# Moving head 0's decay and the weight preparation in a two-layer backbone's gated linear attention

## The chip, the cores and the metric

The kernel runs on one core of a Trainium2 chip. The metric is the device time of one execution in microseconds. The core has five engines that run their own instruction queues and wait for one another by semaphores: PE (TensorE, the matmuls), ACT (ScalarE), DVE (VectorE), POOL (GpSimd) and SP (SyncE, which here issues the loads).

## The reference

Two layers process 256 tokens `x` and, beside them, 256 context tokens `xc`. Each layer has a feed-forward part, a mixer and a second feed-forward part. The second layer computes queries and outputs for `x` alone, so most tiles there have 256 columns instead of 512. The change touches the mixer:

```python
def gla_log_decay(lowrank, w, b):
    logit = (lowrank @ w + b).astype(jnp.float32)
    return (jax.nn.log_sigmoid(logit) / GLA_GATE_TEMP).reshape(B, T, GLA_HEADS, GLA_KEY_DIM)

def step(s, inp):                      # gated linear attention, both directions in time
    qc, kc, vc, gc = inp
    b = jnp.cumsum(gc, axis=1)
    o_inter = jnp.einsum('bchd,bhde->bche', qc * jnp.exp(b), s)
    decay = jnp.exp(jnp.where(causal, b[:, :, None] - b[:, None, :], -jnp.inf))
    a = jnp.einsum('bijhd,bjhd->bhij', qc[:, :, None] * decay, kc)
    ...
    s_new = jnp.exp(b_last)[..., None] * s + jnp.einsum('bchd,bche->bhde', kc * jnp.exp(b_last[:, None] - b), vc)

def gla_output(o, r, w):
    return rmsnorm(o, w).reshape(B, T, GLA_V_W) * jax.nn.silu(r)

def merge_branches(y_attn, y_gla, gate_a, gate_g, w_ba, w_bg, w_out):
    return (jax.nn.sigmoid(gate_a) * (y_attn @ w_ba) + jax.nn.sigmoid(gate_g) * (y_gla @ w_bg)) @ w_out
```

The linear attention has 4 heads with keys of 128 and values of 256 columns. Everything is float32.

## The kernel before

**Precision by splitting.** A float32 product is computed as three fast products. Each operand is split into a high half (rounded) and a low half (the remainder), and `mm3` issues high by high, high by low and low by high (lines 1363 to 1365). The activations are kept split (`hH`, `hL`).

**Units of weights.** Weights arrive in "units" of 1024 by 256, numbered in the order of use. SP loads unit n into `raw[n % 2]`. ACT's `prep(n)` writes the high half in two casts (line 556), each of 128 by 1024; it waits for the load and for `half_done`, which says that PE has finished unit n-2. DVE's `prep(n)` subtracts to get the low half in two instructions (line 900), each waiting for its cast. PE waits for `lo_ready`. So every unit passes through ACT and DVE ahead of PE, and the place of `prep` in these two queues decides when PE may start it.

**Order.** Nothing is scheduled by a planner: the order on each engine is the order of the code. In a layer the mixer runs attention, then `gla(l)`, `branch_g(l)` and `out_proj(l)`.

**Start of `gla(l)`.** PE computes a short unit (the low-rank gate inputs), then for heads 0 and 1 the key projection and the query projection (`unit_cols`, two units of two tiles, copied by ACT into `gkq`, line 862). Between these two it computes the gate's logits of head 0 (`logits`, line 1700). ACT also turns the attention gates into sigmoids there (`sigmoids`, line 725), with a table load ahead.

**The decay of a head.** From the logits ACT takes |x|, exp and ln (`decay`, lines 747 to 751), DVE the minimum, the difference and eight running sums (`decay_min`, `decay_sums`, lines 1179 to 1192). That gives `b2` and releases POOL.

**A head** (`gla_head`). PE computes the value projection of the head (`unit_rows`, four blocks), and between its blocks the diagonal (line 1726), the transposes of the weighted keys, called hats here (line 1736), and the first levels. The causal matrix of a block is built from a diagonal and seven levels. A level goes round four engines: POOL takes differences of `b2` (lines 522 to 525), ACT the exponential (`level_exp`, line 777), DVE the product with keys and queries (`level_prod`, line 1230), PE the matmuls (line 1747), and DVE copies the result under a mask into `mrow` (`keep`, line 1211). PE issues level i only after `keep(i-1)`. Later levels stand at fixed places between the matmuls of two further units. In layer 0 the value projection ends ahead of level 2, in layer 1 ahead of level 1. POOL's differences for level i wait for PE's level i-2, since two buffers alternate.

**End of a head.** ACT applies Silu to the last unit's tiles (line 833, with a table load of its own ahead), PE transposes the normalized output (`turn`, line 1709), and DVE multiplies them. `branch_g` follows the fourth head: three tiles over the first six of eight row groups, then, after `yg_ready`, the rest.

Of the kernel before, what the change touches and what calls it, by code (L numbers as in the profile page):

```python
# [15 lines left out]
LN_EXP = "natural_log_exp_and_others"  # L16
# [74 lines left out]
def hybrid_backbone(nc, a, out):  # L91

    ctx = ExitStack()
    with ctx:
# [440 lines left out]
        def _(act):  # L535
# [183 lines left out]
            def sigmoids(l, first, raw_copies):  # L719

                T = qtokens(l)
                nc.scalar.preload_act_table(ACT.Sigmoid)
                act.wait_ge(raw_copies, KT * (l + 1))
                for i in range(4):
                    nc.scalar.activation(gate[:, 2 * i:2 * i + 2, 0:T], gate[:, 2 * i:2 * i + 2, 0:T], ACT.Sigmoid).then_inc(sig_done, 1)
# [27 lines left out]
            def gla_head(l, h, n):  # L753

                q, T = GH * l + h, qtokens(l)
                nb, c = T // P, 9 * (GH * l + h)
                pr = h % 2

                def yg_high(g):

                    for e in range(2):
                        act.wait_ge(yg_f, 2 * (GH * l + g) + e + 1)
                        nc.scalar.copy(actH[:, 2 * g + e, 0:T], sgr[:, g % 2, e, 0:T]).then_inc(yg_hi, 1)

                prep(n + 1)

                act.wait_ge(b_ready, q + 1)
                bv = b2[:].rearrange("p d (n m) -> p d n m", m=P)
                if q:
                    act.wait_ge(st_step, 6 * q)  # L770
                nc.scalar.activation(dec[:, 0, :], bv[:, 0, :, P - 1], ACT.Exp, scale=1.0 / TEMP)
                nc.scalar.activation(dec[:, 1, :], bv[:, 1, :, 0], ACT.Exp, scale=1.0 / TEMP)

                def level_exp(i):

                    act.wait_ge(lv_diff, 8 * q + i + 1)
                    nc.scalar.activation(dq[:, i % 2, :, 0:T], dq[:, i % 2, :, 0:T], ACT.Exp, scale=1.0 / TEMP).then_inc(lv_exp, 1)  # L777

                def gate_g(j):

                    if h < 2:
                        return
                    t = 4 * (h - 2) + j
                    act.wait_ge(half_done, 2 * (n + 1) + j + 1)
                    act.wait_ge(br_done, 2 * KT * l + t + 1)
                    nc.scalar.copy(gate[:, t, 0:T], PS[:, 2 + j % 2, 0:T]).then_inc(gg_raw, 1)

                act.wait_ge(lv_diff, 8 * q + 1)
                nc.scalar.activation(dq[:, 0, :, :], dq[:, 0, :, :], ACT.Exp, scale=1.0 / TEMP).then_inc(lv_exp, 1)
                act.wait_ge(diag_mm, q + 1)  # L790
                if q:
                    act.wait_ge(o_done, q)
                nc.scalar.activation(A[:, 0:T], PS[:, 5, 0:T], ACT.Copy, scale=2.0).then_inc(diag_ready, 1)
                level_exp(1)
                act.wait_ge(lv_mm, 8 * q + 1)
                nc.scalar.copy(khn[:], PS[:, 6:8, :]).then_inc(kh_ready, 1)
                level_exp(2)
                level_exp(3)
                act.wait_ge(half_done, 2 * (n + 1))
                nc.scalar.copy(gvn[:], PS[:, 0:2, :].rearrange("p a (b c) -> p (a b) c", c=DV)).then_inc(v_gla, 1)  # L800
                prep(n + 2)
                level_exp(4)
                gate_g(0)
                level_exp(5)
                level_exp(6)
                gate_g(1)
                prep(n + 3)
                level_exp(7)
                act.wait_ge(lv_mm, 8 * q + 7)
                nc.scalar.activation(dq[:, 0, :, 0:T], b2[:, :, 0:T], ACT.Exp, scale=1.0 / TEMP).then_inc(lv_exp, 1)  # L810
                gate_g(2)
                gate_g(3)
                prep(n + 4)
                if h == 1:
                    yg_high(0)

                act.wait_ge(o_done, q + 1)
                for b in range(nb):
                    nc.scalar.activation(khn[:, b // 2, b % 2 * DV:b % 2 * DV + DV], PS[:, 6 + b // 2, b % 2 * DV:b % 2 * DV + DV],
                                         ACT.Square, accum_out=small[:, 32 + b:33 + b]).then_inc(o_sq, 1)  # L820
                oq = o_sq_base(l, h) + nb
                act.wait_ge(o_sq, oq)
                nc.scalar.activation(small[:, 36:36 + nb], small[:, 32:32 + nb], ACT.Ln, bias=epsc[:, 0:1], scale=1.0 / DV).then_inc(o_ln, 1)
                act.wait_ge(o_ln, q + 1)
                nc.scalar.activation(small[:, 40:40 + nb], small[:, 36:36 + nb], ACT.Exp, scale=-0.5).then_inc(o_rs, 1)
                if h < GH - 1:
                    decay(l, h + 1)

                nc.scalar.preload_act_table(ACT.Silu)
                act.wait_ge(half_done, 2 * (n + 4))  # L830
                if q > 1:
                    act.wait_ge(yg_ready, q - 1)
                nc.scalar.activation(sgr[:, pr, :, 0:T], PS[:, 2:4, 0:T], ACT.Silu).then_inc(r_ready, 1)
                if h < GH - 1:
                    nc.scalar.preload_act_table_set(LN_EXP)
                else:
                    prep(n + 5)
                if h:
                    yg_high(h)

# [2 lines left out]

            def gla(l):
                n = START[("gla_proj", l)]
                prep(n + 1)
                sigmoids(l, 0, ga_raw)
                act.wait_ge(half_done, 2 * (n + 1))
                nc.scalar.copy(lrT[:], PS[0:32, 2, :]).then_inc(lr_ready, 1)
                u = n + 1  # L850
                for pr in range(2):
                    for z in range(2):
                        T = T2 if z == 0 else qtokens(l)
                        if z and not pr:
                            nc.scalar.preload_act_table_set(LN_EXP)
                            decay(l, 0)
                        prep(u + 1)
                        act.wait_ge(half_done, 2 * (u + 1))
                        if 2 * l + pr:
                            act.wait_ge(lv_prod, 9 * (GH * l + 2 * pr))  # L860
                            act.wait_ge(diag_mm, GH * l + 2 * pr)
                        nc.scalar.activation(gkq[:, :, z, 0:T], PS[:, 2 * z:2 * z + 2, 0:T], ACT.Copy,
                                             scale=1.0 if z == 0 else SCALE).then_inc(kq_ready, 1)
                        u += 1
                    for h in (2 * pr, 2 * pr + 1):
                        gla_head(l, h, u)
                        u += 4
# [25 lines left out]
        def _(dve):  # L893
# [301 lines left out]
            def gla_head(l, h, n):  # L1195
                q, T = GH * l + h, qtokens(l)
                nb, c = T // P, 9 * (GH * l + h)
                pr = h % 2
                prep(n + 1)

                dve.wait_ge(lv_exp, c + 1)
# [49 lines left out]
                dve.wait_ge(diag_ready, q + 1)  # L1251
                level_prod(2)
                keep(1)
                level_prod(3)
                keep(2)
                prep(n + 2)
                level_prod(4)
                keep(3)
                branch_a(0)
# [48 lines left out]
            def gla(l):  # L1308
                n = START[("gla_proj", l)]
                prep(n + 1)  # L1310
                u = n + 1
                for pr in range(2):
                    for z in range(2):
                        if z and not pr:
                            decay_min(l, 0)
                            decay_sums(l, 0)
                        prep(u + 1)
                        u += 1
                    for h in (2 * pr, 2 * pr + 1):
                        gla_head(l, h, u)  # L1320
                        u += 4
# [36 lines left out]
        def _(pe):  # L1358
# [322 lines left out]
            def branch_g(l):  # L1681
                T = qtokens(l)
                n = START[("branch_g", l)]
                pe.wait_ge(st_step, 6 * GH * (l + 1))
                pe.wait_ge(yg_ready, GH * (l + 1) - 1)
                for t in range(3):
                    if t == 2:
                        pe.wait_ge(r_ready, GH * (l + 1))
                    tile_cols(n + t // 2, t % 2, t, actH, actL, T, 0, KT - 2)
                pe.wait_ge(yg_ready, GH * (l + 1))  # L1690
                for t in range(3):
                    tile_cols(n + t // 2, t % 2, t, actH, actL, T, KT - 2, KT)
                for t in range(3, KT):
                    tile_cols(n + t // 2, t % 2, t, actH, actL, T)
# [208 lines left out]
```

## Time and profile before

| | |
|---|---|
| median of 3 runs | 2396.47 us (2394.41 to 2397.44) |
| profiled execution | 2396.47 us |
| its span | 2394.6 us |
| PE busy | 2295.2 us, 96% |
| DVE busy | 1368.7 us, 57% |
| ACT busy | 886.2 us, 37% |
| POOL busy | 180.9 us, 8% |

The span in 40 equal slices, each digit the busy share in tenths; PEclk is the granted clock of PE in tenths of full speed:

```profile
PE   6999999998999999999999999999999989999998
...
DVE  4778722466466464476652277785146646566554
ACT  3322212454544354332222142222135535554442
POOL 0000000000133340000000000000000033230000
PEclk8999999999999999999999999999999999999999
```

POOL's two islands are the two linear attentions: slices 11 to 15 are layer 0, slices 33 to 36 layer 1. The chain that ended last runs through PE for 85% of the span, through DVE for 7% and through ACT for 3%. Matmuls are pipelined: two rows of PE in the timeline overlap, and what counts is the distance of their starts.

### The profile page before, as it was taken

What the parts mean: (1) busy time and instruction counts of PE and PEld (TensorE: products, weight loads), DVE (VectorE), ACT (ScalarE), POOL (GpSimd) and SP (SyncE); (2) the same over time, 40 slices, a digit from 0 to 9 for tenths busy, and PEclk for the clock granted to TensorE, in tenths of its full rate; (3) what the DMA queues carried; (4) which work ended last, traced back from release to release, by engine and by line L of the source; (5) the groups of instructions that cost most, each with busy time, mean ns of one, the idle gap of its engine ahead of it and who ended that gap; (6) DMA issues with size and microseconds to landing.
All of it is one profiled execution on the core that took longest, in us unless ns stands there. A gap on an engine that the chain in (4) does not pass through costs nothing.

```text
span 2394.6 us, 29354 instructions
## 1 busy us (share of the span) xinstructions
PE 2295.2 (96%) x12273; PEld 1938.4 (81%) x12273; DVE 1368.7 (57%) x1780; ACT 886.2 (37%) x1280; POOL 180.9 (8%) x253
## 2 busy tenths in 40 slices
PE   6999999998999999999999999999999989999998
PEld 3888887777788888788888868878878778889998
DVE  4778722466466464476652277785146646566554
ACT  3322212454544354332222142222135535554442
POOL 0000000000133340000000000000000033230000
PEclk8999999999999999999999999999999999999999
DMA  8666532220221212345542346673323222335663
GB/s 287 190 197 195 187 106 88 71 72 25 82 66 58 89 59 82 116 143 164 182 135 99 95 126 191 191 216 138 106 71 107 70 89 89 106 97 156 188 185 132
DMA packets 298251, 302.05 MB, mean 126 GB/s; under 512 B 7392, under 2 KB 268488, under 8 KB 297096
## 3 DMA queue, kind: packets, MB, share of 16 engines
q1 hardware_dynamic: 297696, 300.00, 40.0%
q8 instruction: 97, 1.59, 0.3%
q14 instruction: 34, 0.28, 0.0%
q10 hardware_dynamic: 424, 0.18, 0.0%
HBM read 299.10 MB, written 1.05 MB: 125 GB/s over the span
## 4 chain that ended last, share of the span: by engine, by line
PE 85%; DVE 7%; ACT 3%; issue 2%; DMA 1%; SPq 1%; POOL 1%; DVEq 0%; ACTq 0%
PE PS L1363 25%; PE PS L1364 24%; PE PS L1365 24%; DVE WL L900 2%; PE PS L1501 1%; PE PS L1806 1%; PE PS L1747 1%; PE PS L1440 1%; PE PS L1441 1%; PE PS L1442 1%; PE PS L1758 1%; PE PS L1643 1%; PE PS L1700 1%; PE PS L1467 1%; DVE small L1097 1%
## 5 line engine op out<-in xcount | busy, mean ns | idle before, releaser
L1363 PE MATMUL PS<-hH,WH 128*128 128x512 f32 (+1 forms) x2096 | 763.1, 364 | 15.8 <-DVE hL L969 15.1
L1364 PE MATMUL PS<-hL,WH 128*128 128x512 f32 (+1 forms) x2096 | 751.9, 359 | 0.0
L1365 PE MATMUL PS<-hH,WL 128*128 128x512 f32 (+1 forms) x2096 | 751.3, 358 | 0.0
L900 DVE TENSOR_TENSOR WL<-raw,WH 128x1024 fp32r<-128x1024 f32 x420 | 505.7, 1245 | 408.6 <-ACT WH L556 408.4
L556 ACT CAST WH<-raw 128x1024 fp32r<-128x1024 f32 x420 | 419.9, 1048 | 376.7 <-PE PS L1365 362.5
L1363 PEld LDWEIGHTS PS<-hH,WH 128*128 128x128 f32 x2096 | 398.7, 190 | 89.4 <-issue 30.6
L1365 PEld LDWEIGHTS PS<-hH,WL 128*128 128x128 f32 x2096 | 398.4, 190 | 58.4
L1364 PEld LDWEIGHTS PS<-hL,WH 128*128 128x128 f32 x2096 | 399.0, 190 | 56.9 <-issue 1.2
L925 DVE SCALAR_TENSOR_TENSOR mraw<-mraw,cst 128x1024 f32<-128x1024 f32 x224 | 274.2, 1280 | 18.1 <-DMA mraw<-in_w_mod 18.0
L1363 PE MATMUL PS<-hidH,WH 128*128 128x512 f32 (+1 forms) x704 | 261.3, 371 | 0.0
L1365 PE MATMUL PS<-hidH,WL 128*128 128x512 f32 (+1 forms) x704 | 255.3, 363 | 0.0
L1364 PE MATMUL PS<-hidL,WH 128*128 128x512 f32 (+1 forms) x704 | 255.3, 363 | 0.0
L507 POOL TENSOR_TENSOR dq<-b 128x512 f32<-128x512 f32 x16 | 24.0, 1521 | 1810.4 <-DVE b L1192 1810.4
L1363 PEld LDWEIGHTS PS<-hidH,WH 128*128 128x128 f32 x704 | 132.9, 189 | 23.7 <-issue 3.6
L1364 PEld LDWEIGHTS PS<-hidL,WH 128*128 128x128 f32 x704 | 132.9, 189 | 23.6 <-issue 3.6
L1365 PEld LDWEIGHTS PS<-hidH,WL 128*128 128x128 f32 x704 | 132.9, 189 | 20.5
L608 ACT ACTIVATE sg<-PS 128x512 f32<-128x512 f32 (+1 forms) x44 | 24.0, 545 | 304.1 <-PE PS L1365 304.1
L605 ACT ACTIVATE sg<-PS 128x512 f32<-128x512 f32 (+1 forms) x44 | 24.0, 545 | 249.7 <-PE PS L1365 249.7
L1230 DVE TENSOR_TENSOR dq<-dq,gkq 128x1024 f32<-128x1024 f32 (+1 forms) x56 | 58.2, 1039 | 65.0 <-ACT dq L777 64.7
L1363 PE MATMUL PS<-actH,WH 128*128 128x512 f32 (+1 forms) x256 | 89.4, 349 | 0.6 <-DVE WL L900 0.6
L1023 DVE TENSOR_TENSOR sg<-sg,PS 128x512 f32<-128x512 f32 (+1 forms) x44 | 27.3, 620 | 106.2 <-ACT sg L608 106.2
L1365 PE MATMUL PS<-actH,WL 128*128 128x512 f32 (+1 forms) x256 | 86.2, 337 | 0.0
(197 smaller groups left out, 2711.0 us busy)
## 6 DMA issues: line engine op xcount, KB each, us to landing
raw<-in_ffn_w SPq DMA_DIRECT2D x176, 512.0 KB, 5.2
mraw<-in_w_mod SPq DMA_DIRECT2D x128, 512.0 KB, 4.7
raw<-in_w_in SPq DMA_DIRECT2D x54, 1024.0 KB, 5.3
raw<-in_ffn_w SPq DMA_DIRECT2D x44, 1024.0 KB, 4.9
raw<-in_w_branch_attn SPq DMA_DIRECT2D x8, 1024.0 KB, 5.2
raw<-in_w_branch_gla SPq DMA_DIRECT2D x8, 1024.0 KB, 5.3
raw<-in_w_out SPq DMA_DIRECT2D x8, 1024.0 KB, 5.2
mfirst_b<-in_w_mod SPq DMA_DIRECT2D x4, 1024.0 KB, 10.2
```

Source lines behind the costliest of these rows:

```text
L507: ins = nc.gpsimd.tensor_tensor(dq[:, 0, d, :].rearrange("p (n m) -> p n m", m=P), b[:, :, at:at + 1].to_broadcast([P, NTB, P]), b, ALU.su ...
L556: nc.scalar.copy(half(WH, n % 2, e, rows), half(raw, n % 2, e, rows)).then_inc(hi_ready, 1)
L605: nc.scalar.activation(sg[:, 0, 0:T], PS[:, 0, 0:T], ACT.Silu).then_inc(silu_done, 1)
L608: nc.scalar.activation(sg[:, 1, 0:T], PS[:, 1, 0:T], ACT.Silu).then_inc(silu_done, 1)
L900: nc.vector.tensor_tensor(half(WL, n % 2, e, rows), half(raw, n % 2, e, rows), half(WH, n % 2, e, rows).bitcast(F32), ALU.subtract).then_i ...
L925: ins = nc.vector.scalar_tensor_tensor(mod_sums(c), mod_buf(p), by, mod_sums(c), ALU.mult, ALU.add)
L1023: nc.vector.tensor_tensor(sg[:, 1, 0:T], sg[:, 1, 0:T], PS[:, 3, 0:T], ALU.mult).then_inc(gated_b, 1)
L1097: nc.vector.tensor_reduce(small[:, 0:GRP], PS[:, 0:GRP, 0:nkb * P], AX.X, ALU.max).then_inc(at_max, 1)
L1230: nc.vector.tensor_tensor(dq[:, i % 2, :, 0:T], dq[:, i % 2, :, 0:T], gkq[:, pr, :, 0:T], ALU.mult).then_inc(lv_prod, 1)
L1363: mm(o, wh, ah, start=start, stop=False)
L1364: mm(o, wh, al, start=False, stop=False)
L1365: return mm(o, wl, ah, start=False, stop=stop)
```

## The change

ACT, DVE and one wait of PE are touched; no instruction is added or dropped.

1. ACT's decay of head 0, with its table load, moves from between the two projections into the head, ahead of the head's first `prep`. DVE's minimum and sums of head 0 move to the same place. PE's logits stay where they were.
2. In `gla` ACT does the sigmoids ahead of `prep(n + 1)`.
3. In every head, `prep(n + 2)` moves ahead of level 3 on ACT and on DVE.
4. In the last head ACT does `prep(n + 5)` ahead of the Silu and its table load.
5. In `branch_g` PE waits for the last Silu (`r_ready`) ahead of the first tile and not ahead of the third.

```diff
@@ ACT, gla_head
+                if h == 0:
+                    nc.scalar.preload_act_table_set(LN_EXP)
+                    decay(l, h)
                 prep(n + 1)
...
                 level_exp(2)
-                level_exp(3)
                 act.wait_ge(half_done, 2 * (n + 1))
                 nc.scalar.copy(gvn[:], PS[:, 0:2, :].rearrange("p a (b c) -> p (a b) c", c=DV)).then_inc(v_gla, 1)
                 prep(n + 2)
+                level_exp(3)
                 level_exp(4)
...
                 if h < GH - 1:
                     decay(l, h + 1)
+                else:
+                    prep(n + 5)
 
                 nc.scalar.preload_act_table(ACT.Silu)
...
                 if h < GH - 1:
                     nc.scalar.preload_act_table_set(LN_EXP)
-                else:
-                    prep(n + 5)
@@ ACT, gla
+                sigmoids(l, 0, ga_raw)
                 prep(n + 1)
-                sigmoids(l, 0, ga_raw)
...
-                        if z and not pr:
-                            nc.scalar.preload_act_table_set(LN_EXP)
-                            decay(l, 0)
                         prep(u + 1)
@@ DVE, gla_head
+                if h == 0:
+                    decay_min(l, h)
+                    decay_sums(l, h)
                 prep(n + 1)
...
                 keep(1)
+                prep(n + 2)
                 level_prod(3)
                 keep(2)
-                prep(n + 2)
                 level_prod(4)
@@ DVE, gla
-                        if z and not pr:
-                            decay_min(l, 0)
-                            decay_sums(l, 0)
                         prep(u + 1)
@@ PE, branch_g
                 pe.wait_ge(st_step, 6 * GH * (l + 1))
+                pe.wait_ge(r_ready, GH * (l + 1))
                 pe.wait_ge(yg_ready, GH * (l + 1) - 1)
                 for t in range(3):
-                    if t == 2:
-                        pe.wait_ge(r_ready, GH * (l + 1))
                     tile_cols(n + t // 2, t % 2, t, actH, actL, T, 0, KT - 2)
```

ACT at the start of layer 0's linear attention, before. L556 are the casts of a unit, L725 the sigmoids, L862 the copies of the two projections, L747 to L751 the decay:

```order
L556 CAST WH<-raw 128x8x128 x2
L722 ACT_TABLE_LOAD
L725 ACTIVATE mraw<-mraw 128x1024 x4
L849 COPY lrT<-PS 32x512
L556 CAST WH<-raw 128x8x128 x2
L862 ACTIVATE gkq<-PS 128x2x512
L855 ACT_TABLE_LOAD
L747 ACTIVATE b<-PS,vecT 128x512 x2
L749 ACTIVATE b<-b 128x1024
L751 ACTIVATE b<-b,epsc 128x1024
L556 CAST WH<-raw 128x8x128 x2
L862 ACTIVATE gkq<-PS 128x2x512
```

The same place after the change:

```order
L722 ACT_TABLE_LOAD
L725 ACTIVATE mraw<-mraw 128x1024 x4
L556 CAST WH<-raw 128x8x128 x2
L852 COPY lrT<-PS 32x512
L556 CAST WH<-raw 128x8x128 x2
L862 ACTIVATE gkq<-PS 128x2x512
L556 CAST WH<-raw 128x8x128 x2
L862 ACTIVATE gkq<-PS 128x2x512
L766 ACT_TABLE_LOAD
L747 ACTIVATE b<-PS,vecT 128x512 x2
L749 ACTIVATE b<-b 128x1024
L751 ACTIVATE b<-b,epsc 128x1024
```

The first pair of casts has moved behind the sigmoids, and the decay behind the second projection's copy.

DVE in a head of layer 0, before, from the products of the hats and level 1 on. L1230 is a product, L1211 a masked copy, L900 the low half of a unit:

```order
L1204 TENSOR_TENSOR dq<-dq,gkq 128x1024
L1230 TENSOR_TENSOR dq<-dq,gkq 128x1024 x2
L1211 COPY_PREDICATED mrow<-lmask,PS 128x512
L1230 TENSOR_TENSOR dq<-dq,gkq 128x1024
L1211 COPY_PREDICATED mrow<-lmask,PS 128x512
L900 TENSOR_TENSOR WL<-raw,WH 128x8x128 x2
L1230 TENSOR_TENSOR dq<-dq,gkq 128x1024
```

The same place after the change (the products are now L1207 and L1233, the masked copy L1214):

```order
L1207 TENSOR_TENSOR dq<-dq,gkq 128x1024
L1233 TENSOR_TENSOR dq<-dq,gkq 128x1024 x2
L1214 COPY_PREDICATED mrow<-lmask,PS 128x512
L900 TENSOR_TENSOR WL<-raw,WH 128x8x128 x2
L1233 TENSOR_TENSOR dq<-dq,gkq 128x1024
L1214 COPY_PREDICATED mrow<-lmask,PS 128x512
L1233 TENSOR_TENSOR dq<-dq,gkq 128x1024
```

The low half of unit n + 2 now precedes the product of level 3 and the masked copy of level 2.

## Rows read from the trace of the kernel before

**Rows 1.** Waits seen from PE: engine line waited for, total us, times, longest.

```profile
PE PS L1747 <- DVE mrow L1211: 18.5, 16, 2.4
```

**Rows 2.** Timeline of ACT, layer 0: start us, us, instruction, [idle before and releaser].

```profile
617.12 2.00 ACT L556 CAST WH<-raw 128x1024 fp32r<-128x1024 f32 x2
...
619.14 1.28 ACT L722 ACT_TABLE_LOAD   x1
...
620.43 3.91 ACT L725 ACTIVATE mraw<-mraw 128x1024 f32<-128x1024 f32 x4
...
635.71 1.29 ACT L747 ACTIVATE b<-PS,vecT 128x512 f32<-128x512 f32 x2 [0.43 <-DVE dq L1179]
...
638.13 1.15 ACT L751 ACTIVATE b<-b,epsc 128x1024 f32<-128x1024 f32 x1
...
645.98 1.02 ACT L862 ACTIVATE gkq<-PS 128x1024 f32<-128x1024 f32 x1 [4.81 <-PE PS L1365]
```

**Rows 3.** Timeline of DVE, the same stretch.

```profile
618.21 2.36 DVE L900 TENSOR_TENSOR WL<-raw,WH 128x1024 fp32r<-128x1024 f32 x2 [0.26 <-ACT WH L556]
...
639.31 1.23 DVE L1186 TENSOR_TENSOR dq<-dq,b 128x1024 f32<-128x1024 f32 x1 [3.04 <-ACT b L751]
```

**Rows 4.** Timeline of PE, the same stretch: first projection, value projection, hats.

```profile
621.88 0.39 PE L1363 MATMUL PS<-hH,WH 128*128 128x512 f32 x1
...
645.78 0.28 PE L1440 MATMUL PS<-WH,hH 128*128 128x256 f32 x1
...
652.77 1.09 PE L1736 MATMUL PS<-ident,dq 128*128 128x128 f32 x8 [0.19 <-DVE dq L1204]
```

**Rows 5.** Timeline of POOL: the two hat subtractions of heads 0 and 1.

```profile
643.28 4.07 POOL L507 TENSOR_TENSOR dq<-b 128x512 f32<-128x512 f32 x2 [641.07 <-DVE b L1192]
...
706.04 2.04 POOL L507 TENSOR_TENSOR dq<-b 128x512 f32<-128x512 f32 x2 [24.00 <-DVE b L1192]
```

**Rows 6.** Timeline of DVE, layer 0, head 1: level 2's copy, level 4's product.

```profile
726.90 0.74 DVE L1211 COPY_PREDICATED mrow<-lmask,PS 128x512 f32<-128x512 uint8 x1
...
730.70 1.63 DVE L1230 TENSOR_TENSOR dq<-dq,gkq 128x1024 f32<-128x1024 f32 x1
```

**Rows 7.** Timeline of PE, layer 1: value projection, hats, levels 1, 3, 4.

```profile
1936.30 0.55 PE L1440 MATMUL PS<-WH,hH 128*128 128x256 f32 x1 [4.82 <-DVE WL L900]
...
1948.15 1.04 PE L1736 MATMUL PS<-ident,dq 128*128 128x128 f32 x8
...
1951.90 0.61 PE L1747 MATMUL PS<-dq 128*128 128x128 f32 x4
...
1956.00 0.68 PE L1747 MATMUL PS<-dq 128*128 128x128 f32 x4 [0.54 <-DVE mrow L1211]
...
1960.52 0.68 PE L1747 MATMUL PS<-dq 128*128 128x128 f32 x4 [2.41 <-DVE mrow L1211]
```

**Rows 8.** Timeline of PE, head 1 of layer 0: levels 2, 3 and 4.

```profile
723.57 1.06 PE L1747 MATMUL PS<-dq 128*128 128x128 f32 x8
...
727.91 1.05 PE L1747 MATMUL PS<-dq 128*128 128x128 f32 x8
...
733.12 1.13 PE L1747 MATMUL PS<-dq 128*128 128x128 f32 x8 [0.72 <-DVE mrow L1211]
```

**Rows 9.** Timeline of ACT, head 1 of layer 0: the value copy.

```profile
725.24 1.00 ACT L800 COPY gvn<-PS 128x1024 f32<-128x1024 f32 x1
```

**Rows 10.** Timeline of PE, end of layer 0's last head: the transposes.

```profile
918.76 1.04 PE L1709 MATMUL PS<-ident,khn 128*128 128x128 f32 x8
```

**Rows 11.** Timeline of PE: a wait of 3.04 us in layer 1's last normalization.

```profile
2193.90 0.35 PE L1363 MATMUL PS<-hH,WH 128*128 128x256 f32 x1 [3.04 <-DVE hL L969]
```

**Rows 12.** Stretches: us, busy PE, PEld, DVE, ACT, POOL; clock, DMA, GB/s.

```profile
1936.30:1943.30 7.00, 7.00 (x36) 7.00 (x37) 3.52 (x3) 1.06 (x1) 5.46 (x6) 0.56 0.90 289
2193.90:2199.90 6.00, 6.00 (x38) 6.00 (x39) 5.10 (x13) 4.29 (x7) 0.00 (x0) 0.72 0.60 167
1960.50:1966.50 6.00, 5.98 (x41) 5.68 (x42) 2.91 (x7) 2.08 (x3) 2.56 (x7) 1.00 0.53 171
```

## The prediction

> **What bounds the kernel now.** I read the page first: PE is busy 96% of the span and the granted clock is at its full level almost throughout, so a microsecond of PE idle is a microsecond of time unless an idle stretch that stands behind it shrinks. The table of waits seen from PE comes next. Of the region that the change touches it names one large entry, the level matmuls waiting for DVE's masked copy, 16 times in all [rows 1]: four in layer 0 and twelve in layer 1. Then I read the engines' timelines in three places: where the gated linear attention begins, inside a head, and where the second branch projection begins. ACT and DVE idle there often; what matters is only which of their instructions PE reads next.
>
> I use one handover of about 0.05 us between engines, so small differences below 0.2 us mean nothing.
>
> **Part 1, sigmoids ahead of the next weights.** The casts of the second unit run at 617.12, right behind the last attention result, and the table load and the four sigmoids follow: 1.28 and 3.91 us [rows 2]. In the new order these 5.2 us stand ahead of the casts, which begin at 622.35. DVE's low half starts about 1.1 us after the first cast and a pair takes 2.36 [rows 3], so its first half is ready at 622.35 + 1.1 + 1.2 = 624.65. PE reads it from 621.88 on [rows 4]. It waits 2.75 us. In layer 1 the sigmoids are half as long (256 tokens) and the place is reached later in ACT's work; the same sum leaves 1.0 us there.
>
> **Part 2, the decay of head 0 moved behind both projections.** Now the chain logits, decay, running sums, POOL's differences begins while PE computes the second projection, and it is ready just in time: the transposes of the weighted keys (the "hats") start at 652.77 with 0.19 us of idle [rows 4]. In the new order ACT reaches the decay only after copying the second projection. That copy starts at 645.98 + 2.75 = 648.75. From there, in order: copy 1.02, table load 1.28, the decay's instructions from 635.71 to 639.28, 3.57, all [rows 2]; DVE's subtraction and eight scans, from 639.31 to POOL's start at 643.28, 3.97 [rows 3, 5]; POOL's two subtractions 4.07 beside DVE's weight pair, which stands behind the scans again [rows 5]; ACT's exponential 1.05; DVE's product 1.63, the form at 730.70 [rows 6]. Sum 16.6: hats at 665.4 instead of 652.77, 12.6 us later (the 2.75 included). Nothing on PE's queue can pass: the waiting transposes have the third block of the value projection, all levels and both branch tiles behind them. The new cover is only two blocks of that projection and the diagonal, 652.6 − 645.8 = 6.8 us.
>
> In layer 1 there is a counter-gain. There the second projection is half as long, and the weights of the value projection, queued behind the decay on DVE, make PE wait 4.82 us [rows 7]. This wait goes. What is late next is the chain above: the projection ends near 1931.5 + 1.0 = 1932.5, and 16.6 minus 0.4 for the smaller copy gives hats at 1948.7 against 1948.15 now [rows 7]. So the 4.82 us, and the slow clock behind them, turn into an idle time of some 6 us ahead of the hats: +0.55.
>
> A rule of the Trainium skill bears on POOL's term. POOL's pair took 2.04 us with DVE away and 4.07 beside DVE's weight pair [rows 5]. SBUF — State Buffer, "Who interferes with whom", says that a DVE operation with two SBUF inputs and a GpSimd operation that reads SBUF lock each other out for a whole instruction. By it the term would be 2.04 + 2.36 = 4.40, by the row it is 4.07; the trace agrees with the rule, and the sum would be 0.3 larger.
>
> **Part 3, weights before level 3, in all eight heads.** In layer 0 the value projection ends where level 2 starts, at 723.57 [rows 8]. Now the exponential of level 3 goes first, then the copy and two casts. The copy, 1.00 long, starts at 725.24 today [rows 9]; in the new order the copy starts at 723.75, the casts at 724.65 and 725.6, and level 3's exponential ends at 727.7. DVE waits for the first cast and subtracts both halves, with POOL active: like the pair that now fills the time from the masked copy's end at 727.64 to 730.70, about 3.1 us [rows 6], so 725.8 to 728.95. Then the product 1.3 to 1.6 and the masked copy 0.74: 731.0. Level 3 starts at 731.0 instead of 727.91 [rows 8], an idle time of 3.1 us. Level 4's wait of 0.72 [rows 8] disappears: it would start at 731.0 + (733.12 − 0.72 − 727.91) = 735.5, not 733.12. Net +2.3 us a head, four heads: +9.2. Nothing later takes it back, since levels 5 to 7 show no waits in layer 0. Bounds for a head: −0.72 if the pair is hidden, +3.1 if level 4's wait stays.
>
> In layer 1 the projection ends before level 1, at 1951.9. Copy 1.0, first cast 1.0, the pair 2.4, then product and masked copy at half length (0.8 and 0.45, estimates from the full forms in [rows 6]), and handovers: level 3 at 1957.7 against 1956.00. Level 4 follows 1960.52 − 2.41 − 1956.00 = 2.1 later, at 1959.8, and not at 1960.52 [rows 7]. Net −0.7, four heads: −2.8.
>
> **Part 4, the last head's weights ahead of Silu, and PE's wait moved up.** ACT's casts need the end of the same tile as the Silu does. Now the Silu starts at once. In the new order 2.0 of casts, a table load of 1.28, which used to run ahead of time, and 1.03 of Silu stand between the tile's end at 918.76 and the release [rows 2, 10]: 923.2. PE's wait for it, which stood before the third tile, now stands before the first, with only the transposes (0.8) as cover: it would start at 919.6. Idle 3.6 us. DVE's gating starts at 923.2 either way, and the six-step tiles (12 us) still cover it. In layer 1 the Silu is 0.4 shorter and a later wait of 0.6 is absorbed: 2.7. Together 6.3.
>
> **Part 5, the clock.** After the idle times of 4.82 and 3.04 us the granted clock of the next stretches is 0.56 over 7 us and 0.72 over 6 us [rows 7, 11, 12]: the lower level, 1.2 GHz, for part of it, a loss of 7 × 0.44 = 3.1 and 6 × 0.28 = 1.7 us. New gaps: the hats in layer 0 (about 9 us, 3.1); level 3 in layer 0, four times 3.1 us, 1.7 each, 6.8; the two branch starts, 1.7 each, 3.4; the 2.75 us gap, taken at half a drop, 0.8. In layer 1 the drop before the hats moves behind them: 3.1 that are no longer absorbed. Together 17.2. The bounds are 3.1 (only the longest gap lowers it) and 26 (each of the eight other drops 1.1 us dearer).
>
> **The sum.** 12.6 + 0.55 + 9.2 − 2.8 + 6.3 + 17.2 = 43.05 us on the profiled span of 2394.6, that is 2437.7. Around the span lie 1.87 us, and this execution is also the median of the three: 2439.5, say **2440 us**.
>
> **Rivals.**
> - *The clock holds through 3 us gaps.* For it: the 2.41 us wait at 1960.52 is no shorter than others and left the clock at 1.00 [rows 7, 12]. Against it: 3.04 was enough elsewhere [rows 11, 12]. It saves 6.8 + 0.8: 2432.
> - *The weight pair is hidden in layer 0's heads.* POOL may be past its differences when DVE runs, and level 3 would wait little. Then part 3 gives −0.72 four times in place of +2.3, and no drops: 2440 − 12.1 − 6.8 = 2421. Against it, the casts alone end at 726.6, one microsecond before the masked copy of level 2 ends today.
> - *Faster.* The chain of decay, sums and differences stays hidden under the value projection, so that earlier weights only take waits away: layer 1's 4.82 with its drop of 3.1, and the level waits of 18.5 [rows 1] less about 3: 2396.5 − 23 = 2373. It decides at a chain shorter than PE's cover of 6.8 us; the terms above add up to 16.6, so four of them would have to vanish.
> - *Dearer table loads.* If each load that moved onto the path (six: sigmoid and decay in both layers, Silu in both) held ACT for longer than its row, say as long again, it would add 6 × 1.28, 2447. ScalarE: Activation LUTs, "What ACT_TABLE_LOAD costs" in the Trainium skill adds a drain of about 1.38 us to each switch, 8.3 in all. Against it: the load at 619.14 ends at 620.42 and the sigmoids start at 620.43 [rows 2].
> - *No change*, the waits trading places exactly: it would need parts 2 and 4 to be hidden, 20 us.
>
> **How the numbers follow.** The forecast, 2434 to 2451 with its clock bounds, has 0.60; the holding clock 0.17; the hidden pair 0.11; dear loads 0.04; faster 0.05; no change 0.03. A range from 2422 to 2450 leaves out the faster and unchanged cases and the dearest clock. Within 0.2% means 4.8 us, about what a measurement here can tell from no change. So faster 0.05, same 0.03, slower 0.92.
>
> **What would show it.** In the new profile: PE waits for DVE's product once per layer at the hats, about 9 and 6 us; level 3 in layer 0 waits about 3 us in each head and level 4 not at all; the 4.82 us wait in layer 1 is gone; the second branch's first matmul waits 3.6 us for ACT's Silu; the first key projection waits 2.7 us for DVE's low half. The prediction is wrong if the hats in layer 0 start before 660, or if the level 3 waits are below 1.5 us.

## The result, and the profile after

The changed kernel takes 2439.07 us in the median of four runs (2438.08 to 2442.89), against 2396.8 for the kernel before. The ratio is 1.0184, 95% interval 1.0171 to 1.0197, or +44.1 us (+41.0 to +47.2). In a later set of runs the same kernel gave 1.0189 (1.0175 to 1.0203). The forecast was 2440.

The profiled execution lasted 2435.6 us, below all four timed runs, and its span is 2433.7. Three lines of the page show the same work, 11 us more PE busy time, and new hollows in PE's row: slice 11, where layer 0's linear attention begins, at 7, and slices 32 and 36, ahead of layer 1's linear attention and at its end, at 8, where 9 stood in all three. Slice 33 is at 8 as before: a wait of 7.05 us has taken the place of one of 4.82.

```profile
span 2433.7 us, 29354 instructions
...
PE 2306.6 (95%) x12273; PEld 1947.7 (80%) x12273; DVE 1365.4 (56%) x1780; ACT 886.6 (36%) x1280; POOL 169.9 (7%) x253
...
PE   6999999998799999999999999999999889989998
```

The table of waits seen from PE shows where the idle time is. Columns: who waited for whom, total us, times, longest.

```profile
PE PS L1746 <- DVE mrow L1214: 25.4, 12, 2.9
PE PS L1735 <- DVE dq L1207: 16.6, 3, 9.1
...
PE PS L1363 <- issue: 10.6, 4, 3.7
...
PE PS L1363 <- DVE WL L900: 4.0, 3, 2.6
...
PE PS L1725 <- ACT b L747: 0.9, 1, 0.9
```

The first line answers to [rows 1]: 25.4 us in 12 waits, where 18.5 in 16 stood. The second is new, the hats waiting for DVE's product. The third is called "issue" because the profile sees no releaser there, but two of its four waits, 3.65 us each, stand at the first tile of the second branch, where PE now waits for the Silu. The fourth holds the two waits at the first projection, 2.64 and 0.94, and one of 0.45 that stood at 0.59 before.

The places in PE's timeline, with the idle time before each in brackets:

```profile
626.07 0.50 PE L1363 MATMUL PS<-hH,WH 128*128 128x512 f32 x1 [2.64 <-DVE WL L900]
...
668.72 1.97 PE L1735 MATMUL PS<-ident,dq 128*128 128x128 f32 x8 [9.05 <-DVE dq L1207]
...
686.32 1.13 PE L1746 MATMUL PS<-dq 128*128 128x128 f32 x8 [2.92 <-DVE mrow L1214]
...
751.78 1.13 PE L1746 MATMUL PS<-dq 128*128 128x128 f32 x8 [2.92 <-DVE mrow L1214]
...
953.98 0.47 PE L1363 MATMUL PS<-actH,WH 128*128 128x512 f32 x1 [3.65 <-issue]
...
1981.62 1.97 PE L1735 MATMUL PS<-ident,dq 128*128 128x128 f32 x8 [7.05 <-DVE dq L1207]
...
1993.14 0.68 PE L1746 MATMUL PS<-dq 128*128 128x128 f32 x4 [2.50 <-DVE mrow L1214]
```

The first row answers to 621.88 and the second to 652.77 in [rows 4]. The third and fourth are level 3 of heads 0 and 1, the fourth answers to 727.91 in [rows 8]. The fifth is the first tile of the second branch, the sixth answers to 1948.15 and the seventh to 1956.00 in [rows 7]. The 4.82 us at 1936.30 are gone.

The chain behind the 9.05 us, in the timelines of the engines. On ACT, the copy of the second projection, the table load, |x| of the logits and the last exponential ahead of the hats:

```profile
651.91 1.03 ACT L862 ACTIVATE gkq<-PS 128x1024 f32<-128x1024 f32 x1 [10.12 <-PE PS L1365]
652.96 1.28 ACT L766 ACT_TABLE_LOAD   x1
654.25 1.26 ACT L747 ACTIVATE b<-PS,vecT 128x512 f32<-128x512 f32 x2
...
665.89 1.06 ACT L792 ACTIVATE dq<-dq 128x1024 f32<-128x1024 f32 x1 [3.84 <-POOL dq L507]
```

On DVE, the minimum and the product of the hats:

```profile
657.82 1.23 DVE L1186 TENSOR_TENSOR dq<-dq,b 128x1024 f32<-128x1024 f32 x1 [13.26 <-ACT b L751]
...
666.98 1.68 DVE L1207 TENSOR_TENSOR dq<-dq,gkq 128x1024 f32<-128x1024 f32 x1 [3.02 <-ACT dq L792]
```

On POOL, the pair of differences between them:

```profile
661.80 4.06 POOL L507 TENSOR_TENSOR dq<-b 128x512 f32<-128x512 f32 x2 [659.58 <-DVE b L1192]
```

From the copy at 651.91 to the hats at 668.72 it takes 16.8 us; the sum had 16.6. Every step begins where the one before ends, so all of it is on the path. PE stood idle for 0.92 us at the diagonal and for 9.05 us at the hats. DVE had been idle for 13.26 us when the logarithm arrived: it was free, but nothing was there to do.

Last the clock. Stretches behind the waits above; the column after the five engines' busy times is the granted clock:

```profile
626.00:632.00 6.00, 5.93 (x19) 4.73 (x20) 3.51 (x4) 2.07 (x3) 0.00 (x0) 0.72 0.62 194
668.70:675.70 7.00, 6.98 (x38) 6.98 (x39) 2.02 (x2) 3.13 (x3) 3.38 (x5) 0.58 0.01 3
686.30:692.30 6.00, 5.99 (x34) 5.26 (x35) 3.49 (x4) 1.06 (x1) 3.00 (x5) 1.00 0.38 134
751.80:757.80 6.00, 6.00 (x24) 4.96 (x25) 2.91 (x4) 1.06 (x1) 2.56 (x4) 0.72 0.37 130
840.60:846.60 6.00, 5.98 (x23) 4.96 (x24) 1.71 (x2) 1.17 (x2) 2.56 (x4) 0.72 0.39 135
908.40:914.40 6.00, 6.00 (x35) 5.27 (x36) 2.81 (x3) 1.64 (x2) 3.04 (x5) 1.00 0.35 121
954.00:960.00 6.00, 6.00 (x20) 4.76 (x21) 2.75 (x4) 5.16 (x6) 0.00 (x0) 0.72 0.54 175
```

The third to sixth rows follow four waits of the same 2.92 us, one in each head of layer 0. Two lowered the clock, two did not. The first, fourth, fifth and seventh rows lose 6 x 0.28 = 1.7 us each, as [rows 12] had it, and the second 7 x 0.42 = 2.9.

Ahead of the hats the clock falls while PE still waits:

```profile
660.00:664.00 4.00, 0.00 (x0) 0.00 (x0) 3.97 (x8) 0.31 (x2) 2.20 (x1) 1.00 0.00 0
664.00:668.70 4.70, 0.00 (x0) 0.00 (x0) 1.68 (x1) 1.54 (x2) 4.70 (x6) 0.53 0.75 222
```

A low clock costs nothing while PE is idle, so only PE's busy time counts. In stretches of 1 us, PE's busy time times (1 - clock) sums to 41.0 us in this execution and 30.9 in the one before. So 10.1 us of the 39.1 between the spans are clock, and nearly all the rest is idle time of PE.

### The profile page after: what moved, and what is told of

Its sections match the earlier page's. It is cut to its first block, busy times and chain, and to the rows that moved or that the text cites. A ratio compares the mean times of both kernels' runs of the same rounds, so it can differ in the third digit from the quotient of the medians.

```text
span 2433.7 us, 29354 instructions
## 1 busy us (share of the span) xinstructions
PE 2306.6 (95%) x12273; PEld 1947.7 (80%) x12273; DVE 1365.4 (56%) x1780; ACT 886.6 (36%) x1280; POOL 169.9 (7%) x253
## 4 chain that ended last, share of the span: by engine, by line
PE 86%; DVE 7%; ACT 3%; issue 2%; DMA 1%; SPq 1%; POOL 0%; DVEq 0%; ACTq 0%
PE PS L1363 25%; PE PS L1364 24%; PE PS L1365 24%; DVE WL L900 2%; PE PS L1746 1%; PE PS L1501 1%; PE PS L1805 1%; PE PS L1440 1%; PE PS L1442 1%; PE PS L1441 1%; PE PS L1757 1%; ACT WH L556 1%; PE PS L1643 1%; PE PS L1699 1%; PE PS L1467 1%
## 5 line engine op out<-in xcount | busy, mean ns | idle before, releaser
L900 DVE TENSOR_TENSOR WL<-raw,WH 128x1024 fp32r<-128x1024 f32 x420 | 503.1, 1238 | 440.9 <-ACT WH L556 440.5
L556 ACT CAST WH<-raw 128x1024 fp32r<-128x1024 f32 x420 | 419.5, 1047 | 400.4 <-PE PS L1365 386.6
L1364 PE MATMUL PS<-actL,WH 128*128 128x512 f32 (+1 forms) x256 | 88.4, 345 | 0.0
```

Source lines behind the costliest of these rows:

```text
L556: nc.scalar.copy(half(WH, n % 2, e, rows), half(raw, n % 2, e, rows)).then_inc(hi_ready, 1)
L900: nc.vector.tensor_tensor(half(WL, n % 2, e, rows), half(raw, n % 2, e, rows), half(WH, n % 2, e, rows).bitcast(F32), ALU.subtract).then_i ...
L1364: mm(o, wh, al, start=False, stop=False)
```

## The experiments

Each kernel below was timed against the kernel before, on the same chip; microseconds are the ratio times 2396.8, and the bracket is the 95% interval. The theory under test: each part of the change costs the wait that it makes on PE plus what the clock loses behind it. The main rival: one part, the moved decay, carries it all.

### Part 1 alone

```diff
+                sigmoids(l, 0, ga_raw)
                 prep(n + 1)
-                sigmoids(l, 0, ga_raw)
```

> Part 1 alone: ACT's sigmoids ahead of the second unit's casts, all else as before. Theory (each part costs what its own wait costs): PE waits 2.7 us in layer 0 and 0.95 us in layer 1 for DVE's low half, plus 0 to 1.7 us of slow clock: +3.7 to +5.4 us. Rival (the loss of the change is the moved decay alone, and the wait seen at the first projection is taken back by the hats, which are then waited for less): under +1 us.

Measured: 1.0020 (1.0012 to 1.0029), +4.8 us (+2.9 to +7.0). The waits are 2.65 and 0.95, and in layer 0 the hats show 0.18 as before: nothing is taken back there. The decay and the second projection were both pushed back together. The rival, under 1 us, falls.

### Part 2 alone

The decay's three lines leave `gla` and enter `gla_head` for h = 0, on ACT and DVE, as in the change.

> Part 2 alone: head 0's decay on ACT and DVE moved into the head. Theory: layer 0's hats wait about 9 us, no other wait ahead of them, +9.8 us and +3 us of slow clock; layer 1 loses the 4.82 us wait and gets about 6 us at the hats with the slow clock behind it, -0.4 to +3; together +12.5 to +16 us. Rival (the decay carries the whole change): +35 us or more. Rival (the counter-gain in layer 1 is real): +8 us or less.

Measured: 1.0048 (1.0036 to 1.0061), +11.5 us (+8.6 to +14.6). In PE's timeline, the hats of layer 1:

```profile
1957.02 1.97 PE L1736 MATMUL PS<-ident,dq 128*128 128x128 f32 x8 [7.05 <-DVE dq L1207]
```

The waits are 9.05 and 0.92 in layer 0 and 7.05 in layer 1, less 4.82 and 0.19: 12.0 us. The measured value lies below the expected 12.5 to 16, though its interval reaches in: the waits came as expected, and the slow clock added nothing on balance. The decay is a quarter of the loss, not all of it. And layer 1 gained nothing: its 4.82 came back as 7.05.

### Part 3 alone

```diff
-                level_exp(3)
                 act.wait_ge(half_done, 2 * (n + 1))
...
                 prep(n + 2)
+                level_exp(3)
```

and on DVE `prep(n + 2)` ahead of `level_prod(3)` and `keep(2)`.

> Part 3 alone: prep(n + 2) ahead of level 3 on ACT and DVE in all heads. Theory: level 3 waits 2.9 us in each head of layer 0, level 4's wait goes, +2.2 us a head and +1.6 us where the clock falls; layer 1 -0.4 to -0.8 us a head; together +6 to +13 us. Rival (the weight pair is hidden, only waits go): -3 to -6 us.

Measured: 1.0047 (1.0034 to 1.0060), +11.3 us (+8.2 to +14.4). Level 3 waits 2.92 in all four heads of layer 0, level 4 not at all. PE's timeline in layer 1, head 0, levels 2, 3 and 4:

```profile
1968.04 0.61 PE L1747 MATMUL PS<-dq 128*128 128x128 f32 x4
...
1972.59 0.68 PE L1747 MATMUL PS<-dq 128*128 128x128 f32 x4 [2.51 <-DVE mrow L1211]
...
1975.03 1.05 PE L1747 MATMUL PS<-dq 128*128 128x128 f32 x4
```

One wait of 2.51 stands where 0.54 and 2.41 stood [rows 7], so the gain is 0.44 us a head. In waits the part costs 4 x 2.2 - 4 x 0.44 = 7.0 us. The rest fits the clock: in the profiled execution it falls behind three of the four waits of 2.92 us, 1.7 us each.

### Part 4, with and without the earlier wait

```diff
                 if h < GH - 1:
                     decay(l, h + 1)
+                else:
+                    prep(n + 5)
```

and on PE `r_ready` ahead of the first tile.

> Parts 4 and 5 of the diff together: the last head's prep(n + 5) ahead of the Silu on ACT, and PE's wait for the Silu ahead of the first tile of the second branch. Theory: 3.65 us of idle in both layers and 1 to 2 us of slow clock in each, less 0.5 us absorbed in layer 1: +8.5 to +10.5 us. Rival (the later release of the first tiles only shortens the wait for the gated output): under +2 us.

Measured: 1.0037 (1.0026 to 1.0049), +8.9 us (+6.2 to +11.7), with two waits of 3.65 and 3.66 us. Then the ACT half alone, PE's wait left ahead of the third tile:

> The ACT half of the last part alone: prep(n + 5) ahead of the Silu, PE's wait stays ahead of the third tile. Theory (it is the early wait that makes the late Silu visible): two tiles of six steps cover the 3.65 us, so 0 to +0.3 us. Rival (the late Silu costs by itself, through DVE's gating and the later tiles): +3 us or more.

Measured: 0.9998 (0.9989 to 1.0007), no difference. The late Silu is free as long as two tiles stand ahead of the wait. The early wait alone was not run. The trace of the kernel before says what it would have met: ACT's Silu and PE's first tile in layer 0.

```profile
918.96 1.03 ACT L833 ACTIVATE sgr<-PS 128x1024 f32<-128x1024 f32 x1 [7.49 <-PE PS L1365]
...
919.56 0.47 PE L1363 MATMUL PS<-actH,WH 128*128 128x512 f32 x1
```

The Silu ends at 919.99, and the tile started at 919.56. The early wait would have held PE for about 0.4 us, an estimate from these rows, so most of the 8.9 us comes only when both edits stand together.

### Is the chain to the hats tight?

Part 2, with DVE's low half of unit n + 1 behind the hats' product in head 0:

```diff
                 if h == 0:
                     decay_min(l, h)
                     decay_sums(l, h)
-                prep(n + 1)
+                else:
+                    prep(n + 1)
...
                 nc.vector.tensor_tensor(dq[:, 0, :, :], dq[:, 0, :, :], kk, ALU.mult).then_inc(lv_prod, 1)
+                if h == 0:
+                    prep(n + 1)
```

> Part 2 alone, but in head 0 DVE's low half of unit n + 1 stands behind the hats' product, so that DVE is silent while POOL subtracts. Theory (each microsecond of the chain logits to hats is on the path): POOL's pair takes 2.04 us in place of about 4.07 in both layers, so 3 to 5 us less than part 2 alone. Rival (PE is bound elsewhere, the chain has slack): same time as part 2 alone.

Measured: 1.0041 (1.0027 to 1.0055). In time that is 1.7 us less than part 2 alone by the ratios, where 3 to 5 were expected, and the intervals overlap: by time the theory and its rival are not told apart. The traces tell them apart. POOL's pair, in layer 0:

```profile
655.58 2.04 POOL L507 TENSOR_TENSOR dq<-b 128x512 f32<-128x512 f32 x2 [653.36 <-DVE b L1192]
```

And PE's hats that it leads to:

```profile
660.47 1.97 PE L1739 MATMUL PS<-ident,dq 128*128 128x128 f32 x8 [7.03 <-DVE dq L1208]
```

POOL needs 2.04 us and not 4.06, and the hats wait 7.03 and not 9.05; in layer 1 it is 5.03 and not 7.05. Two microseconds off the chain are two microseconds off the wait, in each layer. The clock hid the gain: the single execution profiled here lost 6.7 us more PE busy time to it than part 2's, which was the fastest of its five. The run also shows that it was DVE's weight pair that held POOL up: with the pair moved away POOL is back at the 2.04 us of [rows 5]. By SBUF — State Buffer, "Who interferes with whom", in the Trainium skill a DVE instruction with two SBUF inputs contends with a GpSimd instruction that reads SBUF, and the trace agrees. A lock for the whole of DVE's pair would give POOL 2.04 + 2.36 = 4.40 us, an estimate; 4.06 was measured.

### Another cure for layer 1's 4.82 us

The decay stays between the projections, but in layer 1 the value projection's weights go ahead of it. ACT:

```diff
+                        early = l and z and not pr
+                        if early:
+                            prep(u + 1)
                         if z and not pr:
                             nc.scalar.preload_act_table_set(LN_EXP)
                             decay(l, 0)
-                        prep(u + 1)
+                        if not early:
+                            prep(u + 1)
```

DVE the same, with `prep(u + 1)` between `decay_min` and `decay_sums`.

> The kernel before, with another cure for layer 1's wait of 4.82 us: between the two projections of layer 1, ACT casts the value projection's unit ahead of the decay and DVE subtracts it between minimum and sums; the decay stays between the projections. Theory: the 4.82 us wait and the slow clock behind it go, the hats start 4 to 6 us earlier with a wait of 1 to 2 us, and the clock stays up: -4 to -8 us. Rival (any order only moves the wait to the hats): -1 to +1 us.

Measured: 0.9976 (0.9967 to 0.9985), -5.8 us (-7.9 to -3.6). The hats of layer 1 in PE's timeline:

```profile
1939.70 1.09 PE L1745 MATMUL PS<-ident,dq 128*128 128x128 f32 x8 [1.51 <-DVE dq L1208]
```

The stretch behind them, with the granted clock after the engines' busy times:

```profile
1939.70:1945.70 6.00, 6.00 (x51) 6.00 (x52) 1.70 (x3) 1.65 (x2) 2.99 (x8) 1.00 0.03 9
```

So the 4.82 us could be removed. The change chose to start the decay after the second projection, and that made the chain late; starting it 2 us late, behind two casts, leaves a wait of 1.51. With part 3 for layer 1 only:

> The same as the run before, and in layer 1 only prep(n + 2) ahead of level 3 in every head. Theory: another -0.4 to -0.8 us a head, so 1.5 to 3 us less than without, -6 to -11 us against the kernel before. Rival (level 3's new wait takes all back): same time as without.

Measured: 0.9968 (0.9956 to 0.9981), -7.7 us (-10.5 to -4.6), not told apart from the run before. Its waits are 1.7 us shorter in all.

### Weights later, not earlier

On top of the cure for the 4.82 us, DVE's pair moves behind level 3's masked copy, and in layer 1 ACT's casts behind the exponential of level 4:

```diff
                 level_prod(3)
                 keep(2)
-                prep(n + 2)
                 level_prod(4)
                 keep(3)
+                prep(n + 2)
                 branch_a(0)
```

> The kernel with layer 1's value unit ahead of the decay, and part 3 turned round: DVE's prep(n + 2) moves behind level 3's masked copy in all heads (ahead of the first branch gate), and in layer 1 ACT's exponential of level 4 goes ahead of the casts. Theory (levels 3 and 4 wait for the weight pair and for nothing else): level 4's waits of 0.72 and 2.42 us go, level 3's stay at 0 and 0.53, and unit n + 2 is still early: 10 to 13 us less than without, -15 to -19 us against the kernel before. Rival (the pair only moves its delay to level 5 or to the unit itself): 0 to 3 us less.

Measured: 0.9914 (0.9900 to 0.9928), -20.6 us (-24.0 to -17.3): 14.9 less than without, where 10 to 13 were expected. Level 4 waits in no head, and nothing waits for the unit; the waits for DVE's masked copy fall from 18.4 to 6.2 us. The clock fits the rest: in the profile of the cure alone it fell behind two of the four waits of 2.42 us at level 4, 1.7 us each, and in this one it falls nowhere behind a level. Then in layer 1 also `prep(n + 3)` behind level 7's masked copy:

> The same, and in layer 1 DVE's prep(n + 3) moves behind level 7's masked copy. Theory: level 7's wait of 0.86 to 1.02 us goes too, the output matmuls start up to 1 us earlier: another 2 to 4 us less. Rival (the sums and the last products behind it are late next): no difference, a wait of about 1 us at the output matmuls.

Measured: 0.9886 (0.9872 to 0.9899), **-27.3 us** (-30.7 to -24.2), the fastest kernel of the study, 2369.8 us in the median of four runs. PE's timeline in layer 1, head 0, levels 1 to 7:

```profile
1941.09 0.61 PE L1762 MATMUL PS<-dq 128*128 128x128 f32 x4
...
1942.61 0.61 PE L1762 MATMUL PS<-dq 128*128 128x128 f32 x4
...
1945.18 0.68 PE L1762 MATMUL PS<-dq 128*128 128x128 f32 x4 [0.53 <-DVE mrow L1218]
...
1947.41 0.68 PE L1762 MATMUL PS<-dq 128*128 128x128 f32 x4
...
1952.31 0.61 PE L1762 MATMUL PS<-dq 128*128 128x128 f32 x4
...
1954.55 0.61 PE L1762 MATMUL PS<-dq 128*128 128x128 f32 x4
...
1956.79 0.61 PE L1762 MATMUL PS<-dq 128*128 128x128 f32 x4
```

One wait of 0.53 is left of three. The step gave 6.7 us by the ratios where 2 to 4 were expected, each ratio being uncertain by some 3 us. The waits for the masked copy fall from 6.2 to 2.1 us, which is worth 4.1. The clock stays at its full level in both linear attentions, but so it did in the run before, from the first projection on; where the other 2.6 us come from is not shown.

### Do the parts add?

Parts 1 and 2 together:

> Parts 1 and 2 together, parts 3 to 5 as before. Theory (the parts add, since each lengthens the same row of waits on PE): +4.8 and +11.5 give +16, within 3 us. Rival (they amplify each other, because the first wait lowers the clock under the second projection and the chain starts later): +20 us or more.

The changed kernel again:

> The changed kernel once more, on one chip with the runs above. Theory (the parts add): the four parts sum to +36.5 us with some 6 us of uncertainty, and the whole lies at +38 to +42. Rival (the whole is more than its parts): +44 or more.

Measured: 1.0095 (1.0081 to 1.0109), +22.8 us (+19.4 to +26.1), for the two parts, and +45.3 us (+41.9 to +48.6) for the whole. Apart, the two parts give 16.3 and all four 36.5 us, each sum with about 4 to 6 us of uncertainty. So the whole looks like more than its parts, by 6 to 9 us, and both expectations that the parts add missed: +16 within 3 us for the pair, +38 to +42 for the whole. Their rivals, +20 or more and +44 or more, fit. In waits the pair is not more: it shows 2.65, 0.92, 9.06, 0.95 and 7.06, exactly those of the single runs. What could be more is the clock. The single profiles do not settle it, since code that no part touches moves by 2 to 4 us of clock between executions (4.8 us of PE's busy time lost in layer 1's attention before, 1.4 after). This stays open.

## Why the prediction was right

By its own steps, against the traces. Where a stage is compared, the difference of PE's positions in the two traces is taken at both ends.

- **Part 1**: 2.75 and 1.0 forecast, 2.64 and 0.94 found.
- **Part 2**: the chain 16.6 forecast, 16.8 found, wait 9.05 forecast as about 9. PE's position at the hats has moved by 15.95, of which 1.4 was there at the end of attention: 14.6, against 12.6 and 0.8 of clock. The missing 1.2 is the clock behind the 2.64 us wait, 1.7 where half a drop, 0.8, was taken, and small remainders. In layer 1 +0.7 by the hats against +0.55; the wait there is 7.05 and not some 6.
- **Part 3, layer 0**: level 3's wait 3.1 forecast, 2.92 found; the pair took 2.84 and not 3.1. Net 2.2 a head against 2.3.
- **Part 3, layer 1**: this term was mis-sized. -0.7 a head was forecast, -0.44 found in the waits. The estimate used half of the full forms for product and copy and left the contention with POOL out of the weight pair, which took 2.57 us and not 2.4. From level 1 of head 0 to the last transposes PE's positions moved by -1.1 us where the sum had -2.8, with three falls of the clock on the way where two stood before.
- **Part 4**: 3.6 forecast in layer 0, 3.65 found, and DVE's gating did not move. In layer 1 2.7 after absorption; the trace has a wait of 3.65, and 0.45 is left of the 0.59 that was to be absorbed, so it is nearer 3.5. That term was too small by 0.8.
- **Part 5**: 17.2 forecast; counted in the same way, 14.6 found in the profiled execution and 16.7 in the second one. The size is near, the places are not. Layer 0's level 3: four falls taken, two and three came, 3.4 and 5.1 us and not 6.8. The first projection: a full fall of 1.7 and not half of one. The hats of layer 1: 1.8 and 1.6 us and not 3.1, since much of the fall passes while PE waits. And the sum had nothing for layer 1's level 3, where the clock falls behind three of four waits of 2.50 us, 1.6 us more than before.

The last point could have been read beforehand. The prediction looked at one wait of 2.41 us, at 1960.52, which left the clock at 1.00 [rows 12]. The stretches behind the waits of 2.42 us in heads 1 and 3 of the same trace show the lower clock:

```profile
2006.10:2012.10 6.00, 6.00 (x27) 5.28 (x28) 1.27 (x3) 1.26 (x2) 2.13 (x5) 0.72 0.54 173
2115.30:2121.30 6.00, 5.97 (x27) 5.31 (x28) 1.14 (x2) 1.27 (x2) 2.18 (x5) 0.72 0.51 171
```

Part of the closeness of 2440 to 2439 is luck. Layer 1's gain and part 4 were too favourable by 1.8 us together, and in the profiled execution the clock term was too large by 2.6. The terms as found add up to 42.3 us, against 43.05; the spans differ by 39.1, since outside the changed stages this execution also lost 1.4 us less to the clock and 1.9 us less to waits, mostly for the first loads. The median run is 3.5 us longer than the profiled one. The bounds were loose too: with 3.1 and 26 us of clock the prediction's own sum gives 2425 to 2448, and it wrote 2434 to 2451. What carried the forecast is the list of waits, 29.8 us of the 44: 3.6 for part 1, 12.0 for part 2, 7.0 for part 3, 7.2 for part 4.

The rivals: "the clock holds" was half true, for two of four waits; the hidden pair was not seen; the faster case fell with the 7.05 us that took the place of 4.82. For dearer table loads, ScalarE: Activation LUTs, "What ACT_TABLE_LOAD costs", in the Trainium skill adds a drain to each switch. The trace does not agree: the load at 652.96 ends at 654.24 and the next instruction starts at 654.25.

## What to carry to other kernels

Work that is needed late, put ahead of a link of a tight chain, costs about its length there: the weight pair ahead of level 3 cost 11 us, while behind level 3, with ACT's casts moved back too in layer 1 and on top of the cure for the 4.82 us, it saved 15. Before a wait is removed by moving its cause, count the chain that the cause releases next, and compare it with the cover that PE has left: here 16.6 us against 6.8. A late release may cost nothing (0.9998) and, by the rows above, an early wait next to nothing, and the two together 8.9 us.

## What was not expected of the hardware

Four waits of the same 2.92 us, with the same work before and behind them, lowered the granted clock in two cases and left it at 1.00 in two. A fall cost 1.6 us more between the next two levels, 6.0 against 4.4. Waits of 2.42 us in the kernel before did the same, two and two. So in this kernel the length of such a wait does not decide whether the clock falls. And part of a fall can pass while PE is idle: behind the wait of 4.82 us it cost 3.1 us of PE's busy time, behind 7.05 only 1.8, behind 9.05 2.9. The timed runs of the changed kernel differ by some 5 us, and a term of clock in a forecast is better given as a range over the number of drops than as a product.
